# First loads, copies and splits of three stages, moved into the stage ahead of each

**Profiler page.** One profiled execution on the slowest core, in us unless ns is written; L12 is line 12 of the kernel. 1 busy time (PEld: TensorE's weight loads), 2 busy tenths in 40 slices (PEclk: granted clock), 3 DMA queues, 4 the chain that ended last, 5 costly groups with the idle time before them and its releaser, 6 DMA issues. The chain is left out here.

```text
span 2922.0 us, 46545 instructions
## 1 busy us (share of the span) xinstructions
PE 2764.1 (95%) x17082; PEld 2542.0 (87%) x17082; DVE 1291.3 (44%) x3011; ACT 826.6 (28%) x1550; POOL 407.8 (14%) x555
## 2 busy tenths in 40 slices
PE   6999999999997899978959999999999999999999
PEld 5888999999997677745648888799999999999999
DVE  7555411444453576434445666445343331233321
ACT  4221111111111344434435666422221110111110
POOL 2112000222221433147600000000000000000000
PEclk8999999999998899989968999999999999999999
DMA  3222122233231678767531112334211123111122
GB/s 132 92 80 76 65 89 100 87 113 106 81 142 58 203 239 240 229 169 221 152 92 52 38 40 76 133 138 154 91 51 43 43 74 108 69 47 46 46 101 91
DMA packets 195028, 307.14 MB, mean 105 GB/s; under 512 B 42175, under 2 KB 147838, under 8 KB 192630
## 3 DMA queue, kind: packets, MB, share of 16 engines
q1 hardware_dynamic: 156722, 223.62, 24.0%
q0 software_dynamic: 19744, 61.10, 5.9%
q10 hardware_dynamic: 18404, 20.41, 2.2%
HBM read 239.78 MB, written 79.29 MB: 109 GB/s over the span
## 5 line engine op out<-in xcount | busy, mean ns | idle before, releaser
L2701 PE MATMUL tr_ps<-tr_act_in_r,tr_w_hi 128*128 128x364 f32 (+1 forms) x2496 | 485.1, 330 | 0.0
L2701 PEld LDWEIGHTS tr_ps<-tr_act_in_r,tr_w_hi 128*128 128x128 f32 x2496 | 426.8, 189 | 0.0
L2701 PE MATMUL tr_ps<-tr_wide_r,tr_w_hi 128*128 128x364 f32 (+1 forms) x1632 | 316.0, 329 | 0.0
L2701 PEld LDWEIGHTS tr_ps<-tr_wide_r,tr_w_hi 128*128 128x128 f32 x1632 | 277.5, 188 | 0.0
L2701 PE MATMUL tr_ps<-tr_act_in_r,tr_w_r 128*128 128x364 f32 (+1 forms) x1248 | 276.8, 330 | 0.0
L2701 PEld LDWEIGHTS tr_ps<-tr_act_in_r,tr_w_r 128*128 128x128 f32 x1248 | 218.2, 189 | 0.5 <-issue 0.5
L64 PE MATMUL hg_ps<-tokens_hi,gw_lo 128*128 128x364 f32 (+1 forms) x576 | 196.3, 341 | 6.9 <-POOLq L94 3.6
L65 PE MATMUL hg_ps<-tokens_r,gw_hi 128*128 128x364 f32 (+1 forms) x576 | 191.6, 333 | 0.0
L66 PE MATMUL hg_ps<-tokens_hi,gw_hi 128*128 128x364 f32 (+1 forms) x576 | 191.3, 332 | 0.0
L2701 PE MATMUL tr_ps<-tr_wide_r,tr_w_r 128*128 128x364 f32 (+1 forms) x816 | 180.1, 329 | 0.0
L2801 ACT ACTIVATE tr_w_hi<-tr_w 128x1024 fp32r<-128x1024 f32 (+2 forms) x76 | 88.8, 1168 | 298.3 <-DMA tr_w<-w_down_in 184.6
(11 more groups left out here) (514 smaller groups left out, 5228.1 us busy)
## 6 DMA issues: line engine op xcount, KB each, us to landing
cc_pages<-cache_in SPq DMA_DIRECT2D x256, 128.0 KB, 3.3
tr_w<-w_gate_up_in SPq DMA_DIRECT2D x44, 512.0 KB, 3.3
sa_v_pages<-cache_in POOLq DMA_DIRECT2D x256, 64.0 KB, 2.6
proj_feat<-hg_g_stage POOLq DMA_DIRECT2D x24, 544.0 KB, 3.8
tr_act_in<-proj_feat SPq DMA_DIRECT2D x24, 544.0 KB, 5.5
gw<-w_gates_in SPq DMA_DIRECT2D x24, 512.0 KB, 4.6
sa_k_pages<-cache_in SPq DMA_DIRECT2D x192, 64.0 KB, 2.9
tr_w<-w_down_in SPq DMA_DIRECT2D x16, 704.0 KB, 4.0
```

The lines of the kernel that those rows point to most:

```text
L2701: last = pe.matmul(ps[:, 3 * bs + c, 0:z - a], wp, xp[:, a:z], start=(k == 0 and n == 0), stop=(k == len(tiles) - 1 and n == 2))
```

**Timings so far.**

| What | Value |
|---|---|
| median of three runs | 2937.07 us |
| the profiled execution's own time, its span | 2923.51 us, 2922.0 us |
| TensorE busy (PE), weight loads (PEld) | 2764.1 us (95%), 2542.0 us (87%) |
| VectorE, ScalarE, POOL busy | 1291.3, 826.6, 407.8 us |
| mean granted TensorE clock | 0.966 of full |
| TensorE waits for the prompt's first queries | 31.2 us, once |
| TensorE waits for the identity tile in compression | 12.5 us, once |
| TensorE waits for the paired pages | 10.0 us, 5 times |
| TensorE waits for sample key pages | 13.0 us, 23 times |

**Computes.**

```python
xn = rms_norm(x, w["norm_mix"])
(hq, hf, hi, hg, su, nq, kc, vc, ksl, vsl, kwn, vwn, ngate, ga, gb, gc) = jnp.split(xn @ w["w_in"], IN_OFFSETS, axis=-1)
...
o_hg, s_hg = hgrn2_scan(...)                       # gate stage; ga, gb, gc are projected beside it
...
full = new_kv if past is None else jnp.concatenate([past["kv"].astype(dt), new_kv], axis=1)
k_cmp = rms_norm(compress(full[:, :, 0], w["cmp_pe"][0], w["cmp_w1"][0], w["cmp_w2"][0]), qkn[1])
v_cmp = compress(full[:, :, 1], w["cmp_pe"][1], w["cmp_w1"][1], w["cmp_w2"][1])
o_cmp, p_cmp = attend_dense(q, k_cmp, v_cmp, dist_c, dist_c >= 0, rel_bias)
idx = select_blocks(p_cmp.sum(axis=2), qpos, n_sel)
o_sel = sel_attend(q, qpos, idx, kb, vb, rel_bias)
...                                                # o_win: attention in a window of 512
o_c = (g[:, :, 0] * o_cmp + g[:, :, 1] * o_sel + g[:, :, 2] * o_win).reshape(B, T, NSA_WIDTH).astype(dt)
m = jax.nn.sigmoid(ga) * (o_a @ wb[0]) + jax.nn.sigmoid(gb) * (o_b @ wb[1]) + jax.nn.sigmoid(gc) * (o_c @ wb[2])
x = x + m @ w["w_out"]
...                                                # then the feed-forward half
```

**Patch.** Tiles that a stage fills first are given fixed places in memory that are free in the stage ahead, with semaphores that live through all of these stages.

- Gate to compression: SyncE loads the first batch's page ids and pages at the end of the gate stage, POOL makes all sixteen pair copies there behind the last store of gates, ScalarE loads the identity and makes the high part of the weights, and TensorE does the 64 small matmuls of the position bias.
- Compression to sample attention: SyncE loads the first window and eight key pages at the end of compression. In the sample stage the wait for the small tables moves to their first use.
- Sample to prompt attention: SyncE loads keys, first queries, tables, gates and values in the sample stage, VectorE splits keys and queries there ahead of its last output, and the prompt stage uses the identity that is there already. The sample's output store moves from POOL to ScalarE, and its end is waited for by a load in the prompt stage. The prompt's gates are finished after its second tile of scores and not ahead of the first.

```diff
@@ hgrn_stage, SyncE
             head(NHG - 1, 0)
+            sp.wait_ge(S["raw_used"], NHG * 3 + 1)
+            sp.dma_start(cc.ids[:], page_table[0:1, 0:PAST // P]).then_inc(cc.ids_in, 16)
+            sp.wait_ge(cc.ids_in, 16)
+            for u in range(2 * cc.SLOTS):
+                if u % 4 == 0:
+                    ids = page_ids(nc, cc.ids, 2 * u, 8, ENG.SP, cache.shape[0])
+                if u >= cc.SLOTS:
+                    sp.wait_ge(cc.paired_set, u - cc.SLOTS + 1)
+                cc.load_unit(sp, cache, ids[2 * (u % 4):2 * (u % 4) + 2], u)
@@ hgrn_stage, POOL
                     pool.dma_start(feat[bass.ds(h * (CHUNKS * P) + (R_GATES + m * P), P), :], g_stage[:, s]).then_inc(g_out[s], 16)
+                    if not more and m == CHUNKS - 1:
+                        for u in range(2 * cc.SLOTS):
+                            pool.wait_ge(cc.unit_in[u % cc.SLOTS], 32 * (u // cc.SLOTS + 1))
+                            cc.pair(pool, u)
@@ hgrn_stage, ScalarE
                     copy_gates(h, LAST, LAST + 1)
+                    act.dma_start(cc.ident[:], ident_in).then_inc(cc.ident_read, 16)
...
+                else:
+                    act.wait_ge(ahead_weights.loaded, 32)
+                    for n in range(2):
+                        act.activation(cc.w1_hi[:, n], ahead_weights.w1[:, n], ACT.Copy).then_inc(cc.w1_hi_set, 1)
                 act.wait_ge(S["out_set"], h + 1)
                 act.dma_start(out_t[bass.ds(h * P, P), :], o[:]).then_inc(S["stored"], 16)
+                if not more:
+                    act.wait_ge(cc.pe_done, 2)
+                    act.activation(cc.hid_bias[:], ps[:, 7, 0:2], ACT.Copy)
@@ hgrn_stage, TensorE
                     gate_pieces(h, 3 * CHUNKS - 1, 3 * CHUNKS)
+                    pe.wait_ge(g_copied, 3 * CHUNKS * NHG + 3)
+                    pe.wait_ge(ahead_weights.loaded, 32)
+                    for n in range(2):
+                        for j in range(16):
+                            last = pe.matmul(ps[:, 7, n:n + 1], ahead_weights.w1[:, n, j], ahead_weights.pe_cols[:, n, j:j + 1], start=(j == 0), stop=(j == 15))
+                        last.then_inc(cc.pe_done, 1)
@@ compress_stage, SyncE
-            for b in range(SB):
+            load_rows(0)
+            for b in range(1, SB):
...
             load_queries()
+            sp.wait_ge(paired_set, NU * SB + PU)
+            for h in range(2):
+                ids = page_ids(nc, table, h * NPG, 4, ENG.SP, cache.shape[0])
+                for a in range(4):
+                    sa.load_page(sp, cache, ids[a], 4 * h + a)
+            sp.wait_ge(tr, nth[("unit", NST - 1, groups[NST - 1] - 1)] + 1)
+            sa.load_window(sp, win_cache, 0)
@@ compress_stage, VectorE
-            dve.wait_ge(pe_done, 1)
-            for s in range(2):
-                dve.wait_ge(w1_hi_set, s + 1)
+            def split_weights(s):
+                dve.wait_ge(cc.pe_done, s + 1)
+                dve.wait_ge(cc.w1_hi_set, s + 1)
                 dve.tensor_tensor(w1_lo[:, s], w1[:, s], w1_hi[:, s], ALU.subtract).then_inc(w1_split, 1)
+            split_weights(0)
...
                 if i == 0:
+                    split_weights(1)
@@ sample_attention_stage, SyncE
+            sp.wait_ge(blk_mm, NP2)
+            pa.load_keys(sp, heads_t, pa.kw_t, 5 * P, pa.win_in)
+            sp.wait_ge(ow_mm, NP2 - 1)
+            pa.load_queries(sp, heads_t, 0)
+            sp.wait_ge(turned, nth[("key", NP2 - 1, NCK - 1, 1)] + 1)
+            pa.load_keys(sp, heads_t, pa.ks_t, 4 * P, pa.sel_in)
+            sp.wait_ge(os_part, NT * (NP2 - 1))
...
+            pa.load_tables(sp, copies, copies_w, 0)
...
@@ sample_attention_stage, ScalarE
-            for m in range(RING // 8):
-                load_fourth(m)
+            load_fourth(1)
             act.dma_start(overlap[:], overlap_in).then_inc(small_in, 16)
             for w, col in enumerate((512 + 384, 1024 + 128)):
                 act.dma_start(new_v[:, w], qkv[TP:T, col:col + P].rearrange("(b q) c -> q b c", q=ST)).then_inc(small_in, 16)
+            for m in range(2, RING // 8):
+                load_fourth(m)
...
+            act.wait_ge(ot_copied, NP2)
+            act.dma_start(out_t[:, TP:T].rearrange("(h d) t -> d h t", d=HD), out_cols[:].rearrange("d h b q -> d h (b q)")).then_inc(last_sample, 16)
@@ sample_attention_stage, VectorE
+            def split_keys(arrived, n, k_t, k_hi, k_lo):
+                dve.wait_ge(arrived, n)
+                dve.tensor_copy(k_hi[:], k_t[:])
+                dve.drain()
+                dve.tensor_tensor(k_lo[:], k_t[:], k_hi[:], ALU.subtract).then_inc(pa.k_split, 1)
+
+            split_keys(pa.win_in, 32, pa.kw_t, pa.kw_hi, pa.kw_lo)
+            split_keys(pa.sel_in, 32, pa.ks_t, pa.ks_hi, pa.ks_lo)
+            dve.wait_ge(pa.head_in[0], 32)
+            dve.wait_ge(sc_mm, NSC * NP2)
+            dve.tensor_copy(pa.q_s[:, 0], pa.q_t[:, 0])
+            dve.drain()
+            dve.tensor_tensor(pa.q_s[HD:P, 0], pa.q_t[HD:P, 0], pa.q_s[HD:P, 0], ALU.subtract).then_inc(pa.q_split, 1)
+            dve.wait_ge(pa.k_zero, 1)
+            split_keys(pa.cmp_in, 16 * 2 * NG, pa.kc_t, pa.kc_hi, pa.kc_lo)
             selected_out(NP2 - 1)
@@ prompt_attention_stage, SyncE
+            sp.wait_ge(ahead.last_sample, 16)
             ahead.load(sp, *ahead_in)
@@ prompt_attention_stage, VectorE
                     bias_and_max(n)
+                    if n == 1:
+                        set_gates()
```

More of the change, by code:

```diff
@@ L825, in load, with __init__, load_unit, pair @@
             engine.dma_start(dst, src).then_inc(self.loaded, 16)
+class CompressFirst:
+    IDENT = 17536
+    PAIRED = 42080
+    W1_HI = PAIRED + 4 * PAST // 256 * 8 * HD
+    PAGES = 102528
+    SLOTS = PAST // 512
+    def __init__(self, nc, new_sem):
+        at = nc.alloc_sbuf_tensor_at
+        self.ident = at("st_ident", [P, P], F32, offset=self.IDENT)
+        self.paired = at("cc_paired", [P, PAST // 256, 4, 2, HD], F32, offset=self.PAIRED)
+        self.w1_hi = at("cc_w1_hi", [P, 2, 16, CMP_HID], R32, offset=self.W1_HI)
+        self.pages = at("cc_pages", [P, self.SLOTS, 2, 256], F32, offset=self.PAGES)
+        self.hid_bias = at("cc_hid_bias", [P, 2], F32, offset=self.PAGES - 32)
+        self.ids = at("cc_first_ids", [1, PAST // P], I32, offset=self.PAGES + 4 * self.SLOTS * 512)
+        self.ids_in, self.ident_read = new_sem("cc_ids_in"), new_sem("cc_ident_read")
+        self.unit_in, self.paired_set = [new_sem(f"cc_unit_in{u}") for u in range(self.SLOTS)], new_sem("cc_paired_set")
+        self.pe_done, self.w1_hi_set = new_sem("cc_pe_done"), new_sem("cc_w1_hi_set")
+    def load_unit(self, engine, cache, ids, u):
+        for j in range(2):
+            engine.dma_start(self.pages[64 * j:64 * j + 64, u % self.SLOTS], cache[ids[j]].rearrange("(p t) c -> p t c", t=2)[:, :, 0:256]).then_inc(self.unit_in[u % self.SLOTS], 16)
+    def pair(self, pool, u):
+        return pool.tensor_copy(self.paired[:, u], self.pages[:, u % self.SLOTS].rearrange("p t (s d) -> p s t d", d=HD)).then_inc(self.paired_set, 1)
@@ new lines, with __init__, load_window, load_page @@
+class SampleFirst:
+    RING = 32
+    def __init__(self, nc, new_sem):
+        at = nc.alloc_sbuf_tensor_at
+        self.k_pages = at("sa_k_pages", [P, self.RING, P], F32, offset=CompressFirst.PAGES)
+        self.win = at("sa_win", [P, 2, 2, 4, 256], F32, offset=CompressFirst.PAIRED)
+        self.k_in, self.win_in = [new_sem(f"sa_k_in{n}") for n in range(self.RING)], [new_sem("sa_win_in0"), new_sem("sa_win_in1")]
+    def load_window(self, engine, win_cache, p):
+        for h in range(2):
+            engine.dma_start(self.win[:, p % 2, h], win_cache[2 * p + h].rearrange("(a p) c -> p a c", p=P)).then_inc(self.win_in[p % 2], 16)
+    def load_page(self, engine, cache, page, x):
+        engine.dma_start(self.k_pages[:, x % self.RING], cache[page][:, 256:384]).then_inc(self.k_in[x % self.RING], 16)
@@ new lines, with __init__, at, load_keys @@
+class PromptFirst:
+    TW = 1920
+    KEYS = CompressFirst.PAGES
+    WIN_KEYS = 25696
+    QUERIES = CompressFirst.PAIRED
+    VALUES = QUERIES + 4 * 2 * 2 * 4 * 256
+    SCALED = VALUES + 4 * 2 * (PAST // P) * P
+    TOP = KEYS + 4 * SampleFirst.RING * P
+    def __init__(self, nc, new_sem):
+        def at(name, shape, offset, dt=F32):
+            return nc.alloc_sbuf_tensor_at("pa_" + name, shape, dt, offset=offset)
+        nb = TP // CMP_STRIDE
+        n = 4 * 2 * TP
+        self.ks_t, self.ks_lo, self.ks_hi = at("ks_t", [P, 2, TP], self.KEYS), at("ks_t_r", [P, 2, TP], self.KEYS, R32), at("ks_hi", [P, 2, TP], self.KEYS + n, R32)
+        self.kw_t, self.kw_lo, self.kw_hi = at("kw_t", [P, 2, TP], self.WIN_KEYS), at("kw_t_r", [P, 2, TP], self.WIN_KEYS, R32), at("kw_hi", [P, 2, TP], self.WIN_KEYS + n, R32)
+        assert self.WIN_KEYS + 2 * n <= self.QUERIES and 2 * n <= 4 * SampleFirst.RING * P
```

(99 more changed lines are left out.)

139 lines of the change are left out of this document (49 added, 90 removed).

**Outcome.** The edit saved 1.4% of the run time.

The changed kernel takes 2892.17 us (median of four runs, 2889.64 to 2899.01) against 2936.04 us before (four runs, 2931.76 to 2937.78). The ratio is 0.9862 with a 95% interval of 0.9842 to 0.9882, that is 35 to 46 us less.

What follows compares the result with a forecast made beforehand. TensorE was taken to be busy for 95% of the span, leaving only its pauses where stages meet; 12 + 5 + 28 = 45 us from 2937 gave 2892 us, with 2879 to 2907 eight times in ten.

Steps and rivals of the forecast that it cites:

- Gate to compression: Between gate stage and compression: eight units ready before the gates end, first split product near 966, a gain of 12 us (8 to 16).
- Compression to sample attention: Start of the sample stage: window and eight key pages loaded earlier, first window scores near 1278.5, not 1283.7, a gain of 5 us.
- Sample to prompt: Before the prompt's first scores: loads and splits move under the sample stage, 3 us left for the barrier, a gain of 28 us.
- The strongest way to a slower kernel: Pair copies at 2.67 us, first product 12 us later, late keys cancel the other gains: about 2949 us; slower given 0.02.

**Why the prediction was right, and where one of its steps was wrong.**

The prediction of 2892 us, as a saving of 12 + 5 + 28 = 45 us at three boundaries between stages, met the measured 2892.17 us. The first and the third term held. The second was worth nothing, and the stage behind it became longer.

**The main cause.** The gain is the 28.7 us that TensorE no longer waits ahead of the prompt attention (31.48 us from the sample stage's last transpose to the prompt's first scores before, 2.80 after), and the 13.5 us at the gate boundary. With the move to the prompt undone alone (its loads, its splits and the sample's output store), that gap was 31.27 us again and the kernel took 2923.43 us, against 2901.06 for the changed kernel on the same chip; with the gate boundary put back alone it took 2912.42.

**Gate to compression, 12 us predicted, 13.5 measured.** The prediction let POOL copy eight units at once and the other eight at the pace of their loads, with the last pair 19 us and the next stage 21 us after the last copy of gates. It was 19.3 and 20.8 us. Then 4.7 us passed until ScalarE had issued its constant loads (5 predicted) and 6.7 us with the turning and splitting of eight groups (8 predicted): the first product followed after 32.1 us, where the sum had put 33.7. That the loads, and not POOL's copies, set the stage's start was tested: with only eight units moved, the next stage began 8 us earlier and the first product still came 2 us later. Not foreseen were 2.9 us less in the compression stage itself (2.0 in a second profile). At most 0.9 us of them are shorter first products, which took 0.47 us in the first profile and 0.77 in the second; the cause of the rest stays open.

**Compression to sample attention, 5 us predicted, none measured.** The step that failed is that earlier first scores carry through to the end of the stage. They came 2.7 us earlier after the last product of compression (17.67 us, not 20.33), half of what was forecast, but the stage's end is set by POOL, which issues the loads of 256 V pages (cached attention values) at 0.70 us each: 180.2 us before, 180.9 after, and 180.3 to 182.5 in every experiment that left the issue to POOL. TensorE came to its last wait for these pages 186.0 us after the last product of compression, where it had been 188.0, and then waited 9.2 us, where it had waited 0.7. With this move alone undone, the kernel lost nothing (2895.16 us, against 2901.06 with it, and the stage 210.1 us, against 210.4). With a quarter of the V pages issued by ScalarE the wait was gone and the stage took 204.6 us, not 210, though the time of the whole kernel (2893.59 us) does not show it. The wait could have been read off the profile before: POOL's issues stood back to back over the whole stage, and the last of them ended 1.6 us before TensorE could go on with the transposes that had waited for the pages.

**A cost that the sum left out.** The sample stage became 8.6 us longer. 2.5 us come from the barrier: the next stage began 5.2 us after the issue of compression's last store, not 2.6, and without the loads of the window and key pages POOL began as early as before. In the six profiles with these loads the next stage began 6.8 to 7.3 us after the window's load was issued, so the store, which stands behind that load in SyncE's queue, probably landed after it; the traces do not show the store's own end. Some 4 us come from the prompt's preloads and splits: the V issue took 0.7 us longer and the last V page was there 4.9 us after its issue, not 1.6; with this move undone it was 1.6 again, and the stage 2.9 us shorter. The other 2.2 us are TensorE at half its clock after the pause.

**Sample to prompt, 28 us predicted, 28.7 measured.** The barrier was reckoned at 3 us; the gap is 2.80. Before, 10.6 of the 31.5 us had gone to the output store and the barrier, 12.8 to the loads of the keys and 8.0 to the splits. The runs undid these together, so what each would have given alone is not shown.

**The sum.** The traces put the three boundaries and compression at 13.5 + 2.9 - 8.6 + 28.7 = 36.5 us, not 45. That lies in the measured interval of 35 to 46 us, near its lower end, and a second set of runs gave 33 us. That the predicted time was met to the microsecond is therefore luck in part: the second boundary came out 13.6 us off its term (5 forecast, 8.6 lost), the other stretches gave back 5.1 us of that, and the scatter of the runs covered the rest. Undone one at a time, the moves were worth 22, 11 and -6 us, together 28 of the 33 us, by medians of runs that spread over 9.5 to 23 us each.

The strongest way to a slower kernel, with every pair copy at 2.67 us, did not come: the longest took 1.13 us.

**What to carry to other kernels.**

Loads and splits moved ahead of a barrier give back the whole wait where the next stage's first work is what waits: 31 us became 3. Before a start is moved forward, look for the engine that is busy without a gap from the stage's first to its last instruction; if that is the queue of an engine that issues transfers, an earlier start of the others ends as a wait for it. A preload can delay the last transfers of the stage that it is put into (here a barrier by 2.5 us, and the last V page by 3.3 us), so keep it behind the stores that the barrier waits for where that can be done, and price what it delays.

**What the runs showed of the hardware.**

- TensorE came out of its 9.2 us pause on V pages at half clock. In the view of stretches of the changed kernel (stretch, length, busy time and instructions of each engine, granted clock, share of the DMA engines, GB/s) it is 1.00 ahead of the pause and 0.50 after it, of the two levels of 2.4 and 1.2 GHz:

```profile
1424.00:1436.00 12.00, 11.11 (x149) 8.70 (x145) 6.27 (x14) 6.41 (x8) 8.44 (x16) 1.00 0.90 219
1436.90:1447.00 10.10, 1.09 (x8) 0.85 (x8) 8.98 (x10) 1.19 (x3) 5.40 (x9) 0.57 0.91 250
1447.10:1450.00 2.90, 2.84 (x20) 2.29 (x20) 0.00 (x0) 0.60 (x1) 0.00 (x0) 0.50 0.45 110
```

  Four transposes then took 1.12 us, not 0.66, and the rest of the stage 2.2 us more; the clock was 1.00 again in the stretch from 1452. So a wait of 9 us cost 11. With the move to the prompt undone the wait was 3.8 us, but the clock behind it was 0.50 too, and the rest of the stage took as long (15.7 us); behind the wait of 0.65 us in the kernel before it was 1.00.
- The first product of compression (512 columns) took 0.47 us or 0.77 us by the clock that it met. With all sixteen units paired ahead, TensorE turned 16 blocks in 3.65 us and, after 2.45 us of waiting, 16 more in 3.32 us; the first product then took 0.47 us in one profile, with a granted clock of 1.00 from 969.4 to 972.0 us. In a second profile of the same kernel, with 2.35 us between the same blocks, the clock of that stretch was 0.50 and the product took 0.77 us. Where TensorE turned the blocks as pages came in, with pauses of 4 to 5 us (before, with eight units moved, and with the gate boundary put back), it took 0.77 us each time.
- POOL's issue of a V page took 535 to 537 ns in all but a few cases, but up to 1312 ns where VectorE split the prompt's keys beside it. With the move to the prompt undone the longest was 627 ns; with a quarter of the pages given to ScalarE, POOL had issued its last page before the splits began, and the longest was 561 ns. The Trainium skill, SBUF — State Buffer, section "Who interferes with whom", says that transfers issued by GpSimd need a port for their descriptors that VectorE can hold, and that those issued by other queues do not. The trace agrees for POOL: its last eight issues took 5.68 us beside the splits, where eight others take 5.03 (two groups of 2.31 and a gap of 0.41). That other queues escape it, no run here shows.
